# Three running sums in PSUM behind the recurrent block's output projection

### What does this kernel compute?

```python
def rmsnorm_2(t, g):
    tf = t.astype(jnp.float32)
    y = tf * lax.rsqrt(jnp.mean(tf * tf, axis=-1, keepdims=True) + EPS)
    return y.astype(t.dtype) * g

def modulate(h, shift, scale):
    return h * (1 + scale) + shift
...
        yl = mixer_out(ul, ol, zl, w_fourier[i], g_gdn[i], w_out[i])
        xl = xl + gt1l * rmsnorm_2(yl, g_post_mix[i])
...
        hl = modulate(rmsnorm_2(xl, g_pre_ffn[i]), sh2l, sc2l)
        xl = xl + gt2l * rmsnorm_2(conv_ffn(hl, w_up[i], w_dwc[i], w_down[i], True), g_post_ffn[i])
```

### What does the change do?

The three running sums are kept in PSUM banks that are free there (`turned[:, 0]`, `scores[:, 1]`, `scores[:, 0]`), and only the last addition of each writes to SBUF. The product of x and a is one scalar_tensor_tensor of VectorE that reads the projection's bank and multiplies by the gain, instead of reading `hT`; it is now VectorE's product and no longer ScalarE's copy that hands the bank back, after both have read it. VectorE adds the products of chunk 7 too, so that TensorE reduces three finished sums and no leftover products, and the sum of x² is reduced ahead of the norm of y.

```diff
         late_squared, LATE_SQUARED = ab_copied, 2
+        aa_part, xa_part, xx_part = turned[:, 0, :], scores[:, 1, :], scores[:, 0, :]
...
+        def copied(d):
+
+            return LATE_SQUARED + (3 * d + 2 if d else 1)
...
+            def residual_sum(n, total):
+
+                for t in range(TB):
+                    at = n * TB + t
+                    last = nc.tensor.matmul(turned[:, 1, at:at + 1], total[:, t * P:(t + 1) * P], ones[:, 0:1],
+                                            start=(at == 0), stop=True, skip_group_check=True)
+                return last
+
+            def residual_squares():
+
+                pe.wait_ge(p_gated, TB)
+                pe.wait_ge(late_added, sums_after(KC - 3) + 1)
+                residual_sum(0, xx_sum)
+
             def residual_stats():
 
-                pe.wait_ge(late_added, sums_after(KC - 2))
-                pe.wait_ge(p_gated, TB)
-                for n, total in enumerate((xx_sum, xa_sum, aa_sum)):
-                    for t in range(TB):
-                        at = n * TB + t
-                        nc.tensor.matmul(turned[:, 1, at:at + 1], total[:, t * P:(t + 1) * P], ones[:, 0:1],
-                                         start=(at == 0), stop=True, skip_group_check=True)
-                pe.wait_ge(late_squared, LATE_SQUARED + 2 * KC)
-                pe.wait_ge(xa_done, XA_DONE + KC)
-                for n, part in enumerate((xa[:, 1, :], aa[:, 1, :])):
-                    for t in range(TB):
-                        at = (n + 1) * TB + t
-                        last = nc.tensor.matmul(turned[:, 1, at:at + 1], part[:, t * P:(t + 1) * P], ones[:, 0:1],
-                                                start=False, stop=True, skip_group_check=True)
-                last.then_inc(o_ready, 1)
+                pe.wait_ge(late_added, sums_after(KC - 2) + 2)
+                residual_sum(2, aa_sum)
+                residual_sum(1, xa_sum).then_inc(o_ready, 1)
...
             fill(KC * KC)
+            residual_squares()
             norm_stats(3)
             residual_stats()
...
-                nc.scalar.activation(hT[:, d, :], src, ACT.Copy, scale=gain[:, 2, d:d + 1]).then_inc(done, 1)
+                nc.scalar.activation(hT[:, d, :], src, ACT.Copy, scale=gain[:, 2, d:d + 1]).then_inc(late_squared, 1)
...
-                act.wait_ge(evacuated[bank_of((TAIL, "out2", d))], evac_count((TAIL, "out2", d)))
+                act.wait_ge(late_squared, copied(d))
...
             for k in range(KC):
-                key = (TAIL, "out2", k)
-                evac_wait(key)
+                src, done = result((TAIL, "out2", k))
                 if k >= 2:
                     dve.wait_ge(late_added, sums_after(max(1, k - 2)))
-                nc.vector.tensor_tensor(xa[:, k % 2, :], xT[:, k, :], hT[:, k, :], ALU.mult).then_inc(xa_done, 1)
+                dve.wait_ge(late_squared, copied(k))
+                nc.vector.scalar_tensor_tensor(out=xa[:, k % 2, :], in0=src, scalar=gain[:, 2, k:k + 1], in1=xT[:, k, :],
+                                               op0=ALU.mult, op1=ALU.mult).then_inc(done, 1)
                 if k < KC - 1:
-                    dve.wait_ge(late_squared, LATE_SQUARED + 2 * k + 2)
+                    dve.wait_ge(late_squared, copied(k) + (2 if k == 0 else 1))
                     if k:
                         dve.wait_ge(late_added, sums_after(k - 1))
-                    nc.vector.tensor_tensor(xx_sum, xx_sum if k else xx[:, 0, :], xx[:, (k + 1) % 2, :], ALU.add
-                                            ).then_inc(late_added, 1)
-                if 0 < k < KC - 1:
-                    dve.wait_ge(late_squared, LATE_SQUARED + 2 * k + 3)
-                    nc.vector.tensor_tensor(aa_sum, aa_sum if k > 1 else aa[:, 0, :], aa[:, k % 2, :], ALU.add
-                                            ).then_inc(late_added, 1)
-                    dve.wait_ge(xa_done, XA_DONE + k + 1)
-                    nc.vector.tensor_tensor(xa_sum, xa_sum if k > 1 else xa[:, 0, :], xa[:, k % 2, :], ALU.add
-                                            ).then_inc(late_added, 1)
+                    if k == 0:
+                        nc.vector.tensor_tensor(xx_part, xx[:, 0, :], xx[:, 1, :], ALU.add).then_inc(late_added, 1)
+                    else:
+                        nc.vector.tensor_tensor(xx_sum if k == KC - 2 else xx_part, xx_part, xx[:, (k + 1) % 2, :], ALU.add
+                                                ).then_inc(late_added, 1)
+                if k:
+                    dve.wait_ge(late_squared, copied(k) + (2 if k < KC - 1 else 1))
+                    if k == KC - 1:
+                        dve.wait_ge(late_added, sums_after(k - 1))
+                    nc.vector.tensor_tensor(aa_sum if k == KC - 1 else aa_part, aa_part if k > 1 else aa[:, 0, :], aa[:, k % 2, :],
+                                            ALU.add).then_inc(late_added, 1)
+                    evac_wait((TAIL, "out2", k))
+                    nc.vector.tensor_tensor(xa_sum if k == KC - 1 else xa_part, xa_part if k > 1 else xa[:, 0, :], xa[:, k % 2, :],
+                                            ALU.add).then_inc(late_added, 1)
```

More of the change, by code:

```diff
@@ L606, in build_program @@
         late_squared, LATE_SQUARED = ab_copied, 2
+        aa_part, xa_part, xx_part = turned[:, 0, :], scores[:, 1, :], scores[:, 0, :]
         late_added, LATE_ADDED = both_var, 2
-        xa_done, XA_DONE = cond_step, 3
         late_var, LATE_VAR = mod_step, 6
```

### What did one profiled run look like?

The page is one execution under the profiler, slowest core; times in us unless marked ns, Lnnn a source line. Parts: engine busy times, 40 slices in busy tenths (PEclk is TensorE's granted clock), DMA queues, the critical chain, the costliest instruction groups (busy, mean ns, idle before and its releaser), DMA issues.

```text
span 3083.4 us, 41557 instructions
## 1 busy us (share of the span) xinstructions
PE 2962.6 (96%) x16720; PEld 2338.7 (76%) x16720; DVE 1435.7 (47%) x2742; ACT 744.2 (24%) x1593; POOL 1618.2 (52%) x1126
## 2 busy tenths in 40 slices
PE   7999999999999999999999999999999987899998
PEld 5767777777777877777777777777878587678886
DVE  4654342354555026533433435552242387787721
ACT  3333331111111023333322111111122223311110
POOL 5434555656555664344555565556634254566664
PEclk9999999999999999999999999999999999899999
DMA  6434444545666544344444456665444000345554
GB/s 217 149 124 137 157 150 158 177 150 177 225 232 225 191 164 168 134 137 150 147 167 156 150 169 231 244 232 185 154 157 137 14 3 23 109 164 191 191 194 141
DMA packets 133711, 492.01 MB, mean 160 GB/s; under 512 B 14848, under 2 KB 14848, under 8 KB 132880
## 3 DMA queue, kind: packets, MB, share of 16 engines
q1 hardware_dynamic: 70736, 260.86, 25.9%
q0 software_dynamic: 61200, 222.85, 20.0%
q10 hardware_dynamic: 1584, 5.64, 0.5%
HBM read 487.17 MB, written 2.13 MB: 159 GB/s over the span
## 4 chain that ended last, share of the span: by engine, by line
PE 83%; DVE 6%; POOL 5%; issue 4%; DMA 1%; ACT 1%; POOLq 0%; DVEq 0%; SPq 0%; ACTq 0%
PE dense L780 22%; PE dense L782 21%; PE dense L781 21%; POOL raw_lo L2703 3%; PE scores L1033 2%; PE O L1067 2%; PE turned L1055 2%; PE scores L780 1%; PE scores L781 1%; PE scores L782 1%; PE O L1101 1%; DMA weights_hi<-stream 1%; PE dense L1224 1%; PE O L843 1%; PE scores L1087 1%
## 5 line engine op out<-in xcount | busy, mean ns | idle before, releaser
L2703 POOL TENSOR_TENSOR raw_lo<-raw,weights_hi 128x1024 fp32r<-128x1024 f32 x425 | 1021.1, 2403 | 70.4 <-DMA raw<-stream 36.9
L780 PE MATMUL dense<-h_hi,weights_hi 128*128 128x512 f32 x2208 | 889.2, 403 | 11.0 <-DVE h_lo L1904 9.3
L782 PE MATMUL dense<-h_hi,raw_lo 128*128 128x512 f32 x2208 | 866.4, 392 | 0.0
L781 PE MATMUL dense<-h_lo,weights_hi 128*128 128x512 f32 x2208 | 865.7, 392 | 0.0
L2693 POOL DMA_DIRECT2D weights_hi<-stream x425 | 244.7, 576 | 1157.5 <-PE dense L782 1041.5
L780 PEld LDWEIGHTS dense<-h_hi,weights_hi 128*128 128x128 f32 x2208 | 418.2, 189 | 138.4 <-issue 50.4
L782 PEld LDWEIGHTS dense<-h_hi,raw_lo 128*128 128x128 f32 x2208 | 417.6, 189 | 90.7
L781 PEld LDWEIGHTS dense<-h_lo,weights_hi 128*128 128x128 f32 x2208 | 419.1, 190 | 80.8
L780 PE MATMUL dense<-hidden_hi,weights_hi 128*128 128x512 f32 x528 | 206.8, 392 | 2.0 <-POOL raw_lo L2703 2.0
L781 PE MATMUL dense<-hidden_lo,weights_hi 128*128 128x512 f32 x528 | 206.1, 390 | 0.0
L782 PE MATMUL dense<-hidden_hi,raw_lo 128*128 128x512 f32 x528 | 206.0, 390 | 0.0
(11 more groups left out here) (424 smaller groups left out, 4442.6 us busy)
## 6 DMA issues: line engine op xcount, KB each, us to landing
raw<-stream SPq DMA_DIRECT2D x473, 512.0 KB, 3.5
weights_hi<-stream POOLq DMA_DIRECT2D x425, 512.0 KB, 4.6
decays<-stream ACTq DMA_DIRECT2D x8, 512.0 KB, 4.2
gates<-f_scratch SPq DMA_DIRECT2D x2, 1536.0 KB, 8.9
x<-x_in SPq DMA_DIRECT2D x2, 1024.0 KB, 7.6
dft<-dft SPq DMA_DIRECT2D x4, 512.0 KB, 5.2
out<-x SPq DMA_DIRECT2D x4, 512.0 KB, 2.6
gates<-f_scratch SPq DMA_DIRECT2D x2, 512.0 KB, 4.2
```

The costliest lines, as they stand in the source:

```text
L780: nc.tensor.matmul(to, wh, xh, start=first, stop=False)
L781: nc.tensor.matmul(to, wh, xl, start=False, stop=False)
L782: return nc.tensor.matmul(to, wl, xh, start=False, stop=final)
L2703: nc.gpsimd.tensor_tensor(lo, src, hi, ALU.subtract).then_inc(weights_lo, 1)
```

### How fast was the old version?

| what | value |
|---|---|
| median of 3 runs | 3087.28 us (3082.64 to 3088.22) |
| the profiled execution | 3085.24 us |
| its span | 3083.4 us |
| TensorE matmul | 2962.6 us, 96% |
| VectorE | 1435.7 us, 47% |
| ScalarE | 744.2 us, 24% |
| GpSimd | 1618.2 us, 52% |
| granted TensorE clock, mean | 0.982 |
| last matmul of the projection starts | 2677.41 us |

### Faster or slower?

The edit hardly moved the run time (-0.22%).

The kernel after takes 3080.44 us (median of 14 runs, 3073.52 to 3082.27) against 3087.28 us (14 runs, 3080.23 to 3088.57): a ratio of 0.9978, 95% interval 0.9971 to 0.9985, so 4.6 to 9.0 us less. The profiled execution spans 3075.8 us against 3083.4 us. Of these 7.6 us, 2.54 us were there when the projection ended: its last matmul ends at 2677.80 us before and at 2675.26 us after (start plus duration), and its first one already starts 3.55 us earlier (2629.56 against 2633.11 us), ahead of everything that the change touches.

A forecast was written before the change was run, and what follows sets the result against it. Time was taken to hang on what follows the projection's last matmul: TensorE's sums, held by VectorE's late running sum. The second power 6.6 us earlier, perhaps 7 us with first rows ready, gave 3080.3 us, between 3076.0 and 3084.5.

The forecast's parts named there:

- VectorE keeps up: Behind the last projection: with operands in PSUM, two ScalarE operations, then VectorE's product and two additions of about 0.7 us end near 2681.0.
- The feared other side: VectorE's PSUM operations wait for GpSimd too, backlog stays, two more additions: gain nothing or loss of 2 us, 3089 us.
- Forty passes in 4.8 us: TensorE behind the projection: 40 one-column passes instead of 56, eight per 0.95 us if the clock stays up, end near 2682.6.
- GpSimd's order holds the gain at 6.6 us: GpSimd's first power, weight subtraction and weight issue precede the second power, which ends near 2686.3 instead of 2692.91 us.
- Nothing later swallows it: Behind the second power: GpSimd's additions to x and the feed-forward projection shift with it; TensorE has no slack to swallow 6.6 us.
- first rows ready in time: At the feed-forward projection: with its first rows ready in time, the gain may be 7 us instead of 6.6 us.

### Why was the prediction right, and which of its steps missed?

**The main cause.** The times in this part are counted from the end of the output projection's last matmul. The second power is GpSimd's operation that turns the variance of the new x into its reciprocal root; the feed-forward part waits for it. The kernel got faster because VectorE's running sums no longer wait for GpSimd. Before, six products and additions with both operands in SBUF met GpSimd's subtraction of weights (2.4 us) and took 2.89 to 4.43 us instead of 0.68 us; five of them lasted until GpSimd's next operation, the addition of squares (1.3 us), was over as well. VectorE fell behind the projection, and TensorE had to wait until 4.51 us behind it for the last running sum. With only the sums and products moved to PSUM and TensorE's reductions as before, the second power started 5.15 us earlier, out of the 6.07 us of the whole change: 2.91 us because TensorE's first 24 one-column passes began earlier, and 2.23 us because they then ran ahead of the fall of the granted clock. With the subtraction cut to 64 columns for six weight tiles, whose low part is so left out, and everything left in SBUF, the additions took 0.68 us and the wait was gone as well; together with the fewer sums on TensorE the power then started 7.91 us behind the projection, against 8.00 us after the change and 13.16 us with the fewer sums alone.

The Trainium skill, "SBUF — State Buffer", section "Who interferes with whom", says that a DVE instruction with two SBUF inputs contends with a GpSimd instruction that reads SBUF, and that one with at most one SBUF input, outside the 2-port modes, does not. The traces agree: 0.69 us with an operand in PSUM, and 2.49 us for the one addition after the change that reads two SBUF operands and writes PSUM. The Trainium skill, "SBUF — State Buffer", section "SBUF: two separate sides", says that whichever starts first gets the port pair for its whole instruction. The starts in the rows don't fit this: in the kernel before, the addition that starts at 2673.13 us, 0.12 us before GpSimd's subtraction, ends 0.55 us after GpSimd's next operation, and three more of the six start ahead of the subtraction and wait for it all the same. Whether a row's start is the moment at which the ports are taken, no run here shows.

**VectorE keeps up: right.** The prediction put the last sum 3.2 us behind the projection (2681.0 against 2677.80 us); it ended 3.29 us behind (2678.55 against 2675.26 us). The feared other side, that operations on PSUM would wait as well, did not come: no row of the sums with an operand in PSUM is above 0.75 us.

**Forty passes in 4.8 us: missed.** The prediction let all 40 passes run at the full clock and without a gap, to end 4.8 us behind the projection and the second variance at 5.9 us. The passes ended at 6.91 us and the variance, which the second power waits for, at 7.91 us. TensorE waited 0.77 us for VectorE's last sum, and the last 16 passes took 3.57 us and not 1.9 us. The windows of the kernel after show why. Their columns are the stretch and its length, the busy us (and instructions) of PE, PEld, DVE, ACT and POOL, the granted clock (1.00 is 2.4 GHz, 0.50 is 1.2 GHz), the DMA share and GB/s:

```profile
2675.26:2677.80 2.54, 2.54 (x25) 2.49 (x23) 1.20 (x2) 1.80 (x3) 0.00 (x0) 1.00 0.61 190
2677.80:2678.30 0.50, 0.03 (x1) 0.00 (x0) 0.50 (x2) 0.00 (x0) 0.00 (x0) 0.74 0.22 82
2678.60:2694.50 15.90, 12.73 (x44) 10.62 (x44) 11.21 (x20) 2.89 (x4) 14.54 (x11) 0.50 0.11 33
...
2701.50:2705.00 3.50, 3.28 (x8) 2.24 (x9) 2.24 (x4) 0.99 (x2) 0.00 (x0) 0.56 0.00 0
```

The clock fell between 2677.8 and 2678.3 us, when TensorE had run one-column passes alone since the projection, 24 of them without a gap. In the kernel before it fell later, between 2682.3 and 2683.0 us, after 16 such passes with waits of 0.57 and 2.10 us and the first few of the 24 passes for VectorE's sums:

```profile
2677.80:2682.30 4.50, 1.84 (x17) 1.67 (x15) 4.50 (x9) 2.52 (x5) 0.00 (x0) 1.00 0.36 117
2682.30:2683.00 0.70, 0.69 (x5) 0.69 (x5) 0.63 (x2) 0.00 (x0) 0.00 (x0) 0.71 0.00 0
...
2703.20:2716.00 12.80, 9.86 (x38) 6.46 (x37) 10.69 (x14) 3.58 (x5) 4.70 (x3) 1.00 0.12 30
```

**GpSimd's order holds the gain at 6.6 us: the size nearly right, the reason not.** The prediction expected the second power to wait for GpSimd's first power, subtraction and weight issue and so to start 7.46 us behind the projection. It started at 8.00 us, and GpSimd had been idle for 0.65 us: TensorE's slow passes came last. The gain there was 6.07 us. That the passes' miss of 2 us cost only these 0.54 us is luck: GpSimd's order would have held the power at about 7.4 us even if they had been fast. In the kernel after with the sum of x² reduced behind the norm of y again, the clock fell 4.6 us behind the projection, and GpSimd's weight issue and VectorE's variance ended within 0.03 us of each other (2681.96 and 2681.93 us); the power started at 7.41 us, close to the forecast 7.46 us.

**Nothing later swallows it: not quite, in the profiled execution.** The prediction added 0.4 us for first rows ready in time, and they don't show: the first feed-forward matmul came 6.08 us earlier, as much as the power. At the second feed-forward tile, from which on TensorE runs without gaps, 5.18 us were left, since the clock fell once more: it was 0.56 in the mean from 2701.5 to 2705 us, which the execution before doesn't show. The kernel with the sum of x² put back behind the norm of y doesn't show it either, and its second tile came 6.41 us earlier than before. The sum of the prediction, 7 us, stands beside 6.84 us between the medians; the interval, 4.6 to 9.0 us, holds the 5.18 us of the traces too. VectorE's backlog went as forecast, but that the medians come this near to 7 us is luck, as the traces show 1.7 us less for the part that the change touches.

**What stays open.** The runs don't show what decides when the clock falls. In the eight profiled executions, one of each kernel, it fell 2.6 to 2.8 us behind the projection in four, the kernel after among them, and 4.3 to 4.8 us in four, the kernel before among them; and the gain divides between the halves of the change accordingly. With VectorE's sums no longer late, TensorE's fewer sums moved the second power from 8.92 to 8.00 us (sums in PSUM, the clock falling late in the first and early in the second), from 10.42 to 7.91 us (sums in SBUF and GpSimd's subtraction narrow, early in both) and from 8.92 to 7.41 us (sums in PSUM and x² reduced behind the norm of y, late in both). So they are worth 0.9 to 2.5 us on top, and the runs don't fix the number. Alone, with VectorE's sums still waiting for GpSimd, they brought 0.91 us in the order of the change, and 3.10 us with the sum of x² behind the norm of y.

### What carries over to other kernels?

When an elementwise operation of VectorE shows a few long rows among many short ones, look at what GpSimd does over just those rows. Here one of its two operands in a PSUM bank was enough (0.69 us), and it didn't matter where the result went: an addition with two SBUF operands and its result in PSUM still took 2.49 us. Before reducing a sum earlier in TensorE's queue, make sure that the sum itself is early: with VectorE's sums still waiting for GpSimd, the run with the sum of x² first was 2.19 us slower at the second power (13.16 against 10.97 us), 0.81 us of it in the first eight passes behind the wait, which began 3.4 us behind the projection in both and took 1.84 us at the lower clock and 1.03 us at the higher. Price one-column passes behind a dense stretch at both clock levels: here 0.12 and 0.22 us.

### What was not expected of the hardware?

In five of six cases before the change, a waiting VectorE operation did not get in between two GpSimd operations that follow each other: it lasted through both, 2.4 and 1.3 us. In the sixth it did, and GpSimd's second operation then took 1.73 us instead of 1.3 us. The timeline of the kernel before, while GpSimd's subtraction ran from 2656.94 to 2659.37 us:

```profile
2657.02 2.89 DVE L2613 TENSOR_TENSOR late_sum<-late_sum,late_aa 128x512 f32<-128x512 f32 x1
2659.33 1.73 POOL L2721 TENSOR_TENSOR squares_sum<-squares_sum,squares 128x512 f32<-128x512 f32 x1
```

What sets this case apart stays open. The granted clock fell to 1.2 GHz at about 2.8 us behind the projection in the kernel after, after 24 one-column passes without a gap, and at 4.8 us in the kernel before, after 16 with waits between them and the first few of 24 more, and a pass then cost 0.22 us instead of 0.12 us. In a gain of a few microseconds this alone moves 1.1 to 1.5 us: the same 16 passes took 3.57 us in the kernel after and 2.43 us with only the order of the sums put back, and the same 24 passes 4.32 us and 2.83 us in the two kernels in which VectorE's sums were early and TensorE's reductions those of before.
